# Attention product with V: four of 17 key blocks as three products of rounded parts and remainders

## What was changed

Key blocks 12 to 15 (`SB0`, `SB`) are treated in another way. When V is projected, GpSimd writes a rounded copy and the remainder of the four V tiles into `vhl`, and both go to memory; per head they are loaded back in place of the float32 blocks. VectorE copies the transposed probabilities of these blocks rounded into `ath` (it lies where `at` lies), and then writes the remainder, PSUM minus rounded copy, into the single buffer `atl`. TensorE multiplies these blocks as hi x hi, hi x lo and lo x hi, each in one pass. All four blocks now belong to the half product of the even steps. TensorE's wait for VectorE's copy moves from the odd step to the third part of the even step, and VectorE's wait for the product tightens by one step.

```diff
--- before.py
+++ after.py
@@ -59,6 +59,9 @@
 NORM_AT = {2: 0, 4: 1, 5: 2, 6: 3}
 ITS = H * QT // 4
 TGROUPS = [(0, 4), (4, 4), (8, 4), (12, 4), (16, 1)]
+SB0, SB = TGROUPS[3]
+HALVES = ([0, 1, 2, 3, 12, 4, 13, 14, 15], [5, 6, 7, 8, 9, 10, 11, 16])
+CUTS = ((0, 2, 4, 6, 9), (0, 2, 4, 6, 8))
 PIECES = [(0, 1024), (1024, 1792), (1792, KEYS)]
 WIDE = [512, 384, 384]
 PARTS = [(1, 1024, 1408), (1, 1408, 1792), (2, 1792, KEYS)]
@@ -84,7 +87,7 @@
     spill = {}
 
     for name, shape in (("k", [H, 2, P, KCOLS]), ("q", [H, 2, P, T]), ("v", [H, P, TILES, P]),
-                        ("ga", [H, P, T]), ("cv", [H, 2, P, T]), ("att", [H, P, T])):
+                        ("vs", [2, H, P, SB, P]), ("ga", [H, P, T]), ("cv", [H, 2, P, T]), ("att", [H, P, T])):
         spill[name] = nc.dram_tensor(f"spill_{name}", shape, F32, kind="Internal").ap()
 
     ctx = ExitStack()
@@ -123,6 +126,8 @@
         with ExitStack() as ectx:
             qsl = sb("qsl", [P, 2, GW], F32R, ectx)
             blkr = sb("blkr", [P, P], F32R, ectx)
+        with ExitStack() as vctx:
+            vhl = sb("vhl", [P, 2, SB, P], F32R, vctx)
         cb = sb("cb", [P, D])
         cw = sb("cw", [P, 4])
 
@@ -166,6 +171,8 @@
             with ExitStack() as kctx:
                 sb("kpad", [P, P], F32, kctx)
                 kp = sb("kp", [P, H, T], F32R, kctx)
+            with ExitStack() as hctx:
+                ath = sb("ath", [P, 2, KT, 2 * P], F32R, hctx)
             at = sb("at", [P, 2, KT, 2 * P], F32, bctx)
             vb = sb("vb", [P, KT, P], F32, bctx)
             atto = sb("atto", [P, 2, 2 * P], F32, bctx)
@@ -177,6 +184,7 @@
                 sb("qpad", [P, 9 * H * P], F32, pctx)
                 qp = sb("qp", [P, 2, 2 * H, P], F32R, pctx)
             wo = sb("wo", [P, DJ, 2, DJ, P], F32R, bctx)
+            atl = sb("atl", [P, SB, 2 * P], F32R, bctx)
 
         with ExitStack() as cctx:
             atr = sb("atr", [P, H, N], F32, cctx)
@@ -343,6 +351,10 @@
         t_mm = sem("t_mm")
         t_act = sem("t_act")
         t_dve = sem("t_dve")
+        t_dvh = sem("t_dvh")
+        vs_hi = sem("vs_hi")
+        vs_lo = sem("vs_lo")
+        vs_stored = sem("vs_stored")
         pv_mm = sem("pv_mm")
         att_evac = sem("att_evac")
         att_stored = [sem(f"att_stored{i}") for i in range(2)]
@@ -469,6 +481,11 @@
                     sp.wait_ge(z_used, t + 1)
                     sp.dma_start(spill["v"][:, :, t, :].rearrange("h p e -> p h e"),
                                  vout[t % 2].rearrange("p (h e) -> p h e", h=H)).then_inc(v_stored[t % 2], 16)
+                    if SB0 <= t < SB0 + SB:
+                        sp.wait_ge(vs_lo, t - SB0 + 1)
+                        for hl in range(2):
+                            sp.dma_start(spill["vs"][hl, :, :, t - SB0].rearrange("h p e -> p h e"), f32(vhl[:, hl]))\
+                                .then_inc(vs_stored, 16)
             sp.dma_start(a["new_v"], vout[(TILES - 1) % 2]).then_inc(aux_stored, 16)
 
             for h in range(H):
@@ -511,10 +528,13 @@
                             .then_inc(s_k, 16)
 
             def load_v(head, part):
-                j0, j1 = (0, 9) if part == 0 else (9, KT - 1)
-                sp.dma_start(vb[:, j0:j1], spill["v"][head, :, j0:j1]).then_inc(s_v[part], 16)
-                if part == 1:
-                    sp.dma_start(vb[:, KT - 1], a["cache_v"][:, head * P:(head + 1) * P]).then_inc(s_v[part], 16)
+                if part == 0:
+                    sp.dma_start(vb[:, 0:5], spill["v"][head, :, 0:5]).then_inc(s_v[0], 16)
+                    for hl in range(2):
+                        sp.dma_start(f32(vhl[:, hl]), spill["vs"][hl, head]).then_inc(s_v[0], 16)
+                else:
+                    sp.dma_start(vb[:, 5:SB0], spill["v"][head, :, 5:SB0]).then_inc(s_v[1], 16)
+                    sp.dma_start(vb[:, KT - 1], a["cache_v"][:, head * P:(head + 1) * P]).then_inc(s_v[1], 16)
 
             def load_prompt():
                 for head in range(H):
@@ -691,6 +711,14 @@
             pool.memset(eps[:], EPS).then_inc(zr_ready, 1)
             pool.memset(lamc[:, 0:1], 1.0).then_inc(p_t1, 1)
 
+            for t in range(SB0, SB0 + SB):
+                rows = vout[t % 2].rearrange("p (j e) -> p j e", j=SB)
+                pool.wait_ge(z_used, t + 1)
+                wait(pool, vs_stored, 32 * (t - SB0))
+                pool.tensor_copy(vhl[:, 0], rows).then_inc(vs_hi, 1)
+                pool.wait_ge(vs_hi, t - SB0 + 1)
+                pool.tensor_tensor(vhl[:, 1], rows, f32(vhl[:, 0]), ALU.subtract).then_inc(vs_lo, 1)
+
             pool.wait_ge(s_rope, 16)
 
             def qk_unit(h, u, unit=True, lo=True):
@@ -929,11 +957,16 @@
 
             def product(b, half, part):
 
-                js = (range(0, 9), range(9, KT))[half]
-                cut = (0, 2, 4, 6, 9) if half == 0 else (0, 2, 4, 6, 8)
+                js, cut = HALVES[half], CUTS[half]
+                out = ps[:, 7, b * 2 * P:(b + 1) * 2 * P]
                 for i in range(cut[part], cut[part + 1]):
-                    mm = pe.matmul(ps[:, 7, b * 2 * P:(b + 1) * 2 * P], vb[:, js[i]], at[:, b, js[i], :],
-                                   start=(half == 0 and i == 0), stop=(half == 1 and i == len(js) - 1))
+                    j, first, last = js[i], half == 0 and i == 0, half == 1 and i == len(js) - 1
+                    if SB0 <= j < SB0 + SB:
+                        pe.matmul(out, vhl[:, 0, j - SB0], ath[:, b, j], start=first, stop=False)
+                        pe.matmul(out, vhl[:, 0, j - SB0], atl[:, j - SB0], start=False, stop=False)
+                        mm = pe.matmul(out, vhl[:, 1, j - SB0], ath[:, b, j], start=False, stop=last)
+                    else:
+                        mm = pe.matmul(out, vb[:, j], at[:, b, j, :], start=first, stop=last)
                 if part == 3:
                     mm.then_inc(pv_mm, 1)
 
@@ -973,13 +1006,14 @@
                         half = t % 2
                         b = t // 2
                         if p == 0:
-                            pe.wait_ge(s_v[half], (32 if half else 16) * ((it + 3) // 4))
+                            pe.wait_ge(s_v[half], (32 if half else 48) * ((it + 3) // 4))
                             if half == 0:
                                 pe.wait_ge(t_act, 4 * (n - 3) + 3)
                                 wait(pe, att_evac, 2 * it - (2 if t == 0 else 1))
                             else:
                                 pe.wait_ge(t_act, 4 * (n - 3))
-                                pe.wait_ge(t_dve, n - 3)
+                        if p == 2 and half == 0:
+                            pe.wait_ge(t_dve, n - 2)
                         product(b, half, p)
                     if tr:
                         transposes(n - S_TR, (t - S_TR) % 4, p)
@@ -1082,6 +1116,8 @@
                     act.wait_ge(stored, 32)
                 else:
                     act.wait_ge(v_stored[t % 2], 16 * (t // 2))
+                if SB0 <= t - 2 < SB0 + SB:
+                    act.wait_ge(vs_lo, t - 2 - SB0 + 1)
                 act.activation(vout[t % 2], ps[:, t % BANKS, :], ACT.Copy).then_inc(z_used, 1)
 
             def x_square(g):
@@ -1505,6 +1541,7 @@
                 if g == 6:
                     w_split(4, 0, 4)
             dve.wait_ge(lam_ch, 7)
+            dve.wait_ge(vs_stored, 32 * SB)
             dve.tensor_copy(blkr[:], blk).then_inc(blk_ready, 1)
 
             def square_lo(k, u):
@@ -1727,9 +1764,12 @@
                 j0, cnt = TGROUPS[3]
                 dve.wait_ge(t_mm, 5 * n + 4)
                 if t % 2 == 0:
-                    wait(dve, pv_mm, n - 2)
-                dve.tensor_copy(at[:, t // 2, j0:j0 + cnt, (t % 2) * P:(t % 2 + 1) * P],
-                                trbank(3).rearrange("p (j q) -> p j q", j=cnt)).then_inc(t_dve, 1)
+                    wait(dve, pv_mm, n - 1)
+                cols = slice((t % 2) * P, (t % 2 + 1) * P)
+                src = trbank(3).rearrange("p (j q) -> p j q", j=cnt)
+                dve.tensor_copy(ath[:, t // 2, j0:j0 + cnt, cols], src).then_inc(t_dvh, 1)
+                dve.wait_ge(t_dvh, n + 1)
+                dve.tensor_tensor(atl[:, :, cols], src, f32(ath[:, t // 2, j0:j0 + cnt, cols]), ALU.subtract).then_inc(t_dve, 1)
 
             def combine(n, t):
 
```

## What the kernel has to compute

```python
def _diff_attention(q, k, v, lam):          # 16 blocks of 128 queries, 4 heads
    ...
        s = jnp.einsum('bqhmd,bkhmd->bhmqk', qblk, k).astype(jnp.float32) * scale
        p = jax.nn.softmax(s, axis=-1)
        a = p[:, :, 0] - lam * p[:, :, 1]
        return jnp.einsum('bhqk,bkhe->bqhe', a.astype(v.dtype), v)
```

## Where the time went without the edit

| What | Value |
| --- | --- |
| Median of 3 runs | 1670.04 us |
| Profiled execution: time, span | 1672.84 us, 1671.0 us |
| PE busy | 1627.8 us (97%) |
| DVE busy | 1016.8 us (61%) |
| ACT busy | 873.3 us (52%) |
| POOL busy | 764.3 us (46%) |
| From 1000 to 1200 us: PE, DVE, ACT, POOL busy | 200.00, 167.78, 179.22, 186.27 us |

### Its profile

The page is one execution under the profiler, slowest core; times in us unless marked ns, Lnnn a source line. Parts: engine busy times, 40 slices in busy tenths (PEclk is TensorE's granted clock), DMA queues, the critical chain, the costliest instruction groups (busy, mean ns, idle before and its releaser), DMA issues.

```text
span 1671.0 us, 25614 instructions
## 1 busy us (share of the span) xinstructions
PE 1627.8 (97%) x8476; PEld 1454.4 (87%) x8476; DVE 1016.8 (61%) x1613; ACT 873.3 (52%) x1827; POOL 764.3 (46%) x807
## 2 busy tenths in 40 slices
PE   4999999999999999999979999999999999999999
PEld 2888999999999999999868888888888888889999
DVE  3553676663343344333389988888888888745442
ACT  4564666650010100100189989989898898833320
POOL 0002898960000000000079999999999999800000
PEclk8999999999999999999999999999999999999999
DMA  9662323342131231123153223114211211265441
GB/s 365 215 207 99 125 97 114 112 145 84 58 113 50 71 107 53 59 68 112 54 121 88 81 57 86 41 31 87 62 31 41 58 33 52 73 210 182 177 158 49
DMA packets 126656, 168.08 MB, mean 101 GB/s; under 512 B 10752, under 2 KB 113152, under 8 KB 125696
## 3 DMA queue, kind: packets, MB, share of 16 engines
q1 hardware_dynamic: 121456, 162.80, 30.3%
q10 hardware_dynamic: 5136, 4.46, 0.8%
HBM read 117.15 MB, written 50.07 MB: 100 GB/s over the span
## 4 chain that ended last, share of the span: by engine, by line
PE 87%; DMA 4%; ACT 3%; DVE 3%; issue 1%; SPq 1%; POOL 1%; DVEq 0%; POOLq 0%; ACTq 0%
PE ps L790 40%; PE ps L947 14%; PE ps L935 14%; PE ps L1044 11%; PE ps L927 7%; DMA raw<-in_w_in 1%; DMA scr<-in_xtok 1%; DMA xt<-in_xtok 1%; DVE stt L1764 1%; DMA out_y<-yo 1%; ACT scr L1132 1%; PE ps L842 0%; PE ps L843 0%; ACT e L1324 0%; SPq L419 0%
## 5 line engine op out<-in xcount | busy, mean ns | idle before, releaser
L790 PE MATMUL ps<-hT,w 128*128 128x448 f32 (+1 forms) x3360 | 677.0, 361 | 0.3 <-DVE w L1439 0.3
L790 PEld LDWEIGHTS ps<-hT,w 128*128 128x128 f32 x3360 | 621.1, 188 | 48.9 <-DVE w L1439 1.1
L947 PE MATMUL ps<-kb,qb 128*128 (+2 forms) x1280 | 318.2, 378 | 11.8 <-ACT e L1324 5.2
L1764 DVE TENSOR_REDUCE stt<-ps 128x1 f32<-128x1024 f32 (+1 forms) x256 | 278.0, 1086 | 59.7 <-PE ps L947 59.3
L1324 ACT ACTIVATE e<-ps,stt 128x1024 f32<-128x1024 f32 (+1 forms) x256 | 259.7, 1014 | 75.9 <-DVE stt L1764 69.6
L935 PE MATMUL ps<-at,vb 128*128 128x256 f32 x1088 | 276.6, 380 | 0.7 <-ACT atto L1277 0.5
L740 POOL TENSOR_TENSOR stt<-stt,lamc 128x2 f32<-128x2 f32 x64 | 12.5, 195 | 506.5 <-DVE stt L1790 506.5
L947 PEld LDWEIGHTS ps<-kb,qb 128*128 128x128 f32 x1280 | 215.3, 190 | 30.8 <-issue 6.3
L935 PEld LDWEIGHTS ps<-at,vb 128*128 128x128 f32 x1088 | 198.7, 189 | 29.3 <-ACT atto L1277 3.3
L746 POOL TENSOR_TENSOR e<-e,stt 128x384 f32<-128x384 f32 x192 | 214.4, 1117 | 5.0
L1239 ACT ACTIVATE scr<-ps 128x448 f32<-128x448 f32 (+1 forms) x40 | 20.9, 532 | 310.4 <-PE ps L790 310.3
(11 more groups left out here) (153 smaller groups left out, 1739.6 us busy)
## 6 DMA issues: line engine op xcount, KB each, us to landing
raw<-in_w_in SPq DMA_DIRECT2D x32, 512.0 KB, 4.3
qb<-spill_q SPq DMA_DIRECT2D x256, 64.0 KB, 2.3
scr<-in_xT SPq DMA_DIRECT2D x8, 1024.0 KB, 6.0
raw<-in_w_gate SPq DMA_DIRECT2D x16, 512.0 KB, 4.5
spill_k<-scr SPq DMA_DIRECT2D x32, 224.0 KB, 2.2
spill_q<-scr SPq DMA_DIRECT2D x32, 224.0 KB, 2.2
mixc<-spill_cv SPq DMA_DIRECT2D x8, 896.0 KB, 8.5
xr<-in_xT SPq DMA_DIRECT2D x4, 1792.0 KB, 13.1
```

Of the source, the lines that this page charges most:

```text
L790: mm = pe.matmul(out, slot_of(l, j), rhs_of(r, j), start=(i == 0 and j == 0), stop=(i == 2 and j == DJ - 1))
L947: mm = pe.matmul(out[:, c0 - k0:c1 - k0], qb[:, t, ver, m], keys, start=(ver == 0), stop=(ver == 1))
L1764: dve.tensor_reduce(stt[:, b, 0, 3 * m + c:3 * m + c + 1], pair(c), AX.X, ALU.max, negate=True).then_inc(mx_done, 1)
```

## Timing with the edit

Run time went up by 1.2%.

The kernel with the change takes 1690.85 us (median of 4 runs, 1690.55 to 1695.13) against 1669.7 us before: a ratio of 1.0121, 95% interval 1.0105 to 1.0137, so 21 us slower. The prediction was 1689 us.

A forecast was written before the change was run, and what follows sets the result against it. TensorE was taken as busy nearly without a gap, VectorE's loop almost as long; the subtraction adds 19 us over 64 steps, TensorE's 14 us buy nothing, V operations cost under 3: 1689 us, 80% range 1663 to 1704.

The forecast's parts named there:

- the V stage: Where V is projected: TensorE sets this stage, so the eight GpSimd operations on V should cost under 3 us.
- Subtraction on VectorE: Attention steps, between copy and 768-wide maximum: 0.76 us longer loop against 0.47 us of slack, 0.29 us per step, 19 us.
- slack: Attention steps: VectorE's mean wait for TensorE ahead of the maxima of score bank pairs, 0.47 us.
- What sets the step before the change: Attention steps: TensorE busy nearly without a gap, a second loop through VectorE and ScalarE running almost as long.
- TensorE's gain: Attention block products: three passes at 0.107 us, 0.32 against 0.43 us per block, save 14 us but buy nothing.
- The other side: Attention: VectorE's waits soak up the subtraction, TensorE keeps the pace, 14 us come off, 1656 us; faster by over 0.3%: 0.15.

## Looking back

### Why the prediction was right in its time, and wrong in where the time goes

The measured time, 1690.85 us against 1669.7 before, is within 2 us of the forecast of 1689. The sum behind it was not right. It was 19 us in the 64 attention steps, and the stage in which V is projected was to cost under 3; the chip showed 6.5 and 13.8. Two errors of about the same size cancelled, so the nearness of the total was luck.

**Main cause: the V stage, 13.8 of 21 us.** The prediction said that the eight new GpSimd operations on V fall in a stage that TensorE sets and cost under 3 us. With the V stage put back and everything in attention left as changed, the kernel took 1677.07 us, 13.8 less than the 1690.85 of the whole change. The operations were cheap; what they hold up was not. Their buffer `vhl` shares memory with `blkr`, a block matrix that has to be there before TensorE starts on the first unit of the projection of K, so VectorE wrote `blkr` only after the last store. SyncE waited for the halves ahead of the 2.2 MB load of the rotary tables, which was issued at 139.9 us and not at 132.0, so the last stores went behind it on the same queue. TensorE stood still for 11.2 us, its granted clock fell to 0.50 (1.2 GHz), and the next 48 matmuls took 12.1 us, not 9.9: 13.4 us together. The step that failed was to price the engine's work and not the waits and transfers that hang on it: the diff shows a wait for all stores ahead of the copy of `blkr`, and the prediction passed over it.

The Trainium skill, in "DMA: Bandwidth & Descriptors", section "Queues, rings and completion order", says that each DMA engine takes the descriptors of one ring in their order. The trace agrees as far as it goes: the store of `new_v` took 2.6 us to landing before, and 6.1 us when it was issued behind the load of the tables. In the run with that load moved behind it, and the new stores still ahead, it took 4.6 us.

Taking away the one wait that the profile named, by giving the block matrix a place of its own, brought the kernel only to 1685.63 us. ScalarE waits for another store of the same queue, that of `new_v`, and TensorE then stopped for 7.1 us, 48 matmuls later. Moving the tables' load behind the stores as well cut that to 3.4 us, at a ratio to the kernel before of 1.0061 against 1.009. What is left of the loss was not taken apart by a run.

**Subtraction on VectorE: right that it costs more than the passes give, and that VectorE's loop then sets the step, wrong in size.** Predicted 0.71 us by itself, 0.69 measured. Predicted to lengthen VectorE's loop by 0.76 us against 0.47 us of slack, 19 us in all; attention grew by 7. The multiplication of six elements behind the copy had taken 0.52 us on average (21.6 us for 42), because GpSimd's additions held it, and takes 0.15 us behind the subtraction. So about 0.36 us were already paid, and this is the term that the sum had too large: three steps of four grew from 9.53 to 9.56 us only, and the fourth, in which VectorE also waits 0.3 us for TensorE, to 9.85. With float32 products the subtraction alone took the kernel to 1683.59 us, 13 us more; with three passes, and the V stage as before, it cost 8.2 us.

The Trainium skill, in "SBUF — State Buffer", section "Who interferes with whom", states this as a rule: a VectorE instruction with two SBUF inputs contends with a GpSimd instruction that reads SBUF, and one with at most one SBUF input, outside the two-port modes, does not. The trace agrees: the small multiplication, both inputs in SBUF, ended at 1209.83 us with GpSimd's additions at 1209.80, and the subtraction from PSUM took 0.69 us beside them.

**What sets the step before the change: missed.** The prediction named two loops, TensorE's and VectorE's, and read the slack from VectorE's wait for TensorE. A third was the tightest: GpSimd's additions hold VectorE's small multiplication, and the two operations behind it release the 768-wide maximum, the exponentials and the combination as well as GpSimd's next step, in which GpSimd is itself held for 1.0 us beside the combination (1.81 us for an operation of 0.82) before it comes to its additions. This loop took 9.53 us per step in the kernel before, and just as long with three passes and no subtraction, though TensorE had 0.16 us less to do. With three passes, no subtraction and GpSimd's two additions cut to half their width, the steps fell to 9.34 us and the kernel to 1652.38 us. That shows the limit with three passes; for the kernel before it is read from the equal steps, as the shorter additions were not run there. The margin is small: TensorE's own loop would take 9.50 us with float32 products, by estimate.

**TensorE's gain.** Predicted 14 us, from three passes at 0.107 us, a quarter of a float32 block; they start 0.117 us apart, so a block takes 0.35 us and not 0.43, and the work saved is 10 us. The prediction said that this gain buys nothing. That was nearly right without the subtraction, where the passes brought 1 to 2 us (1668.84 us against 1670.53), and too strong beside it, where they brought 6.5 (1677.07 against 1683.59). Both comparisons take in the new order of the blocks and the changed waits, which no run separates.

**The other side,** 1656 us with the subtraction soaked up by VectorE's waits and TensorE setting the pace, did not come. A part of the subtraction was soaked up, but in a place that the prediction had not looked at, and with GpSimd's loop at 9.53 us there was next to no room for TensorE's gain in any case.

### What to carry to other kernels

A right total is no proof of its terms: divide the measured time at two or three marks of the trace and compare each part with its term. For every operation that a change adds, list what newly waits for it, what shares its memory, and what its transfers now stand in front of; an engine with spare time costs nothing, but a wait on its result at a stage's end can. When a named wait is taken away, expect the next one on the same queue behind it, and when TensorE has less to do and the step stays the same to 0.01 us, look for a loop that does not pass through TensorE.

### What the runs showed of the hardware that was not expected

- VectorE's small multiplication, both inputs in SBUF, was held until GpSimd's addition beside it ended, and this shows as its own duration (0.38 to 0.88 us for six elements, against 0.15) and not as idle time. GpSimd is held by VectorE's combination in the same way: 1.81 us for 384 columns, against 0.82.
- A stall of 11.2 us on TensorE cost 2.2 us more behind it: granted clock 0.50 (1.2 GHz), 48 matmuls in 12.13 us, not 9.89.
- In the kernel before the profile shows TensorE busy in 400.00 of 400 us of attention, and yet another loop sets the step there, by the equal steps of 9.53 us: full busy time does not prove that an engine is the limit.
- Passes of 256 columns in `F32R` start every 0.117 us; float32 blocks of the same width take 0.43 us.
